# Expert rows split into rounded halves once, gathered as halves by rounded one-hot matmuls in two parts in two steps

**Trace summary.** How to read it: one execution, slowest core, us unless ns; L and a number is a source line. 1 busy time by engine, 2 the same in 40 slices (tenths; PEclk the granted TensorE clock), 3 DMA queues, 4 the chain that set the end, 5 groups by cost and what they waited for, 6 DMA issues and landing times.

```text
span 1978.7 us, 24056 instructions
## 1 busy us (share of the span) xinstructions
PE 1805.0 (91%) x10026; PEld 1536.1 (78%) x10026; DVE 1217.1 (62%) x1412; ACT 862.2 (44%) x958; POOL 21.6 (1%) x31
## 2 busy tenths in 40 slices
PE   7998887987888998959988899999999999999996
PEld 6777877687887887759677878888888888888884
DVE  2327454544775663404353578888888888888883
ACT  2322010233433332000443376666666666676662
POOL 0000000000000000000000000000000000000000
PEclk9999999999888898965989799999999999999998
DMA  5241100443244321696532388888888889898970
GB/s 209 98 170 43 43 1 1 190 174 130 100 166 152 121 103 54 264 103 220 186 149 86 128 330 345 344 332 346 341 335 343 342 335 355 330 352 327 351 288 23
DMA packets 63825, 411.03 MB, mean 208 GB/s; under 512 B 21600, under 2 KB 31840, under 8 KB 34784
## 3 DMA queue, kind: packets, MB, share of 16 engines
q1 hardware_dynamic: 41136, 390.74, 52.8%
q10 hardware_dynamic: 20016, 9.26, 2.2%
q0 software_dynamic: 2560, 9.44, 1.7%
HBM read 396.83 MB, written 12.58 MB: 207 GB/s over the span
## 4 chain that ended last, share of the span: by engine, by line
PE 85%; DVE 6%; ACT 3%; issue 2%; DMA 2%; ACTq 1%; DVEq 0%
PE ps L1084 18%; PE ps L1086 18%; PE ps L1085 18%; PE ps L1099 8%; PE ps L1110 4%; PE ps L1472 2%; PE ps L1570 2%; PE ps L1591 1%; PE ps L1511 1%; PE ps L1522 1%; PE ps L1217 1%; PE ps L1212 1%; PE ps L1354 1%; PE ps L1204 1%; PE ps L1616 1%
## 5 line engine op out<-in xcount | busy, mean ns | idle before, releaser
L2218 DVE TENSOR_TENSOR ring_rounded<-ring,arena_rounded 128x2048 fp32r<-128x2048 f32 x132 | 298.0, 2285 | 52.2 <-ACT arena_rounded L1005 51.7
L1085 PE MATMUL ps<-ring_rounded,arena_rounded 128*128 128x512 f32 x704 | 277.3, 394 | 0.0
L1084 PE MATMUL ps<-arena_rounded 128*128 128x256 f32 (+1 forms) x720 | 246.1, 342 | 16.9 <-DVE h_rounded L1924 10.7
L1005 ACT ACTIVATE arena_rounded<-ring 128x2048 fp32r<-128x2048 f32 x132 | 247.4, 1909 | 0.0
L1086 PE MATMUL ps<-arena_rounded,ring_rounded 128*128 128x256 f32 x736 | 214.4, 291 | 0.0
L1998 DVE TENSOR_TENSOR arena<-arena 128x32 f32<-128x32 f32 (+7 forms) x251 | 102.0, 449 | 128.5 <-ACT arena L689 74.3
L1084 PEld LDWEIGHTS ps<-arena_rounded 128*128 128x128 f32 x720 | 137.7, 191 | 32.8 <-issue 15.9
L1085 PEld LDWEIGHTS ps<-ring_rounded,arena_rounded 128*128 128x128 f32 x704 | 132.5, 188 | 29.6
L1086 PEld LDWEIGHTS ps<-arena_rounded,ring_rounded 128*128 128x128 f32 x736 | 146.5, 199 | 0.0
L1946 DVE TENSOR_TENSOR ring_rounded<-ring,arena_rounded 128x1024 fp32r<-128x1024 f32 x48 | 56.5, 1221 | 145.5 <-ACT arena_rounded L846 145.5
L1099 PE MATMUL ps<-h,ring 128*128 128x256 f32 x640 | 141.4, 383 | 4.6 <-DMA ring<-dense_dram 4.6
(11 more groups left out here) (354 smaller groups left out, 3754.8 us busy)
## 6 DMA issues: line engine op xcount, KB each, us to landing
ring<-moe_dram SPq DMA_DIRECT2D x88, 2048.0 KB, 7.6
ring<-moe_dram SPq DMA_DIRECT2D x88, 1024.0 KB, 7.3
ring<-dense_dram SPq DMA_DIRECT2D x31, 2048.0 KB, 7.9
ring<-ffn_dram SPq DMA_DIRECT2D x11, 3072.0 KB, 10.2
s_w<-arena POOLq DMA_DIRECT2D x16, 512.0 KB, 3.9
ring<-s_w SPq DMA_DIRECT2D x4, 2048.0 KB, 8.5
ring<-s_k SPq DMA_DIRECT2D x16, 256.0 KB, 14.0
x<-x_dram ACTq DMA_DIRECT2D x1, 1024.0 KB, 5.0
```

The lines of the kernel that those rows point to most:

```text
L1005: act.activation(high_part, words, ACT.Copy).then_inc(S("weights_high"), 1)
L1084: pe.matmul(out, rows, high_part, start=start, stop=False, skip_group_check=True)
L1085: pe.matmul(out, rows, low_part, start=False, stop=False, skip_group_check=True)
L2218: dve.tensor_tensor(rest, words, in_float32(high_part), ALU.subtract).then_inc(S("weights_low"), 1)
```

**Old kernel.**

| what | before |
|---|---|
| median of three runs | 1977.7 us |
| the profiled execution's own time | 1980.6 us |
| its span | 1978.7 us |
| PE busy (share of the span) | 1805.0 us (91%) |
| DVE busy | 1217.1 us (62%) |
| ACT busy | 862.2 us (44%) |
| chain that ended last: PE, DVE, ACT | 85%, 6%, 3% |
| gather matmuls (L1570), records | 256, median 275 ns |
| weight loads of the gather (L1570), float32 | 256, median 192 ns |
| weight loads of the up and down products (L1085), float32r | 704, median 188 ns |

**Computes.**

```python
def moe_swiglu(h, router, w13, w2):
    t = h.reshape(-1, dm)
    logits = (t @ router).astype(jnp.float32)
    top_v, top_i = lax.top_k(logits, TOP_K)            # TOP_K = 2
    top_w = jax.nn.softmax(top_v, axis=-1)
    gates = jnp.einsum('nk,nke->ne', top_w, jax.nn.one_hot(top_i, N_EXPERTS, dtype=jnp.float32))
    out = jnp.zeros(t.shape, jnp.float32)
    for e in range(N_EXPERTS):                         # 8 experts, D_FF = 2816
        out = out + gates[:, e:e + 1] * swiglu(t, w13[e], w2[e]).astype(jnp.float32)
    return out
```

**Modification.** The transposed rows are split once, on their way out of PSUM: ScalarE writes a rounded `hN_high`, VectorE the rest `hN_low`. The gather multiplies both halves by a rounded one-hot matrix, the rounded half into bank 6 and the rest into bank 7. It works in two parts of four tiles, one in step 6 and one in step 7, and ScalarE alone copies both banks to `hc` and `hc_low`. In the first expert the two parts follow one another, the second after both copies of the first. VectorE no longer subtracts after a gather.

```diff
-TURN_GATES, TAKE_SLOTS, GATHER = 4, 5, 6
+TURN_GATES, TAKE_SLOTS, GATHER = 4, 5, (6, 7)
...
-        hN = ar(0, 2048).rearrange("p (c d) -> p c d", c=2)
-        Gs = ar(2048, 256).rearrange("p (c s) -> p c s", c=2)
+        hN_high = rounded_ar(0, 2048).rearrange("p (c d) -> p c d", c=2)
+        Gs = rounded_ar(2048, 256).rearrange("p (c s) -> p c s", c=2)
...
+        hN_low = [[flat(con_rounded[:, 1:5, :]), flat(con_rounded[:, 5:9, :])], [spent[:, 1536:2048], rounded_ar(13024, 512)]]
...
             for m in range(4):
-                copy_bank(f"hN{m}", hN[:, m // 2, (m % 2) * 512:(m % 2 + 1) * 512])
-
-            def round_rows(i):
-
-                for b in range(2):
-                    act.wait_ge(S("gathered"), 2 * i + b + 1)
-                    act.activation(hc[i % 2][:, 4 * b:4 * b + 4, :].rearrange("p k c -> p (k c)"), ps[6 + b][:, :], ACT.Copy)\
+                act.wait_ge(*is_filled(f"hN{m}"))
+                act.activation(hN_high[:, m // 2, (m % 2) * 512:(m % 2 + 1) * 512], bank(f"hN{m}")[:, :], ACT.Copy).then_inc(S("rows_high"), 1)
+
+            def copy_rows(i, b):
+
+                act.wait_ge(S("gathered"), 2 * i + b + 1)
+                for part, rows in enumerate((hc[i % 2], hc_low[i % 2])):
+                    act.activation(rows[:, 4 * b:4 * b + 4, :].rearrange("p k c -> p (k c)"), ps[6 + part][:, :], ACT.Copy)\
                        .then_inc(S("gather_copied"), 1)
...
-                round_rows(EXPERTS * rnd)
+                for b in range(2):
+                    copy_rows(EXPERTS * rnd, b)
...
-            def gather(i):
-
-                pe.wait_ge(S("slots_ready"), i + 1)
-                if i >= 2:
-                    pe.wait_ge(S("moe_added"), 4 * (i - 1 if i % EXPERTS else i))
-                for b in range(2):
+            def gather(i, b):
+
+                if b == 0:
+                    pe.wait_ge(S("slots_ready"), i + 1)
+                    if i >= 2:
+                        pe.wait_ge(S("moe_added"), 4 * (i - 1 if i % EXPERTS else i))
+                else:
+                    pe.wait_ge(S("gather_copied"), 4 * i + 2)
+                for part in range(2):
                     for k in range(4):
                         for c in range(2):
-                            last = pe.matmul(ps[6 + b][:, k * P:(k + 1) * P], hN[:, c, (4 * b + k) * P:(4 * b + k + 1) * P], Gs[:, c, :],
-                                             start=(c == 0), stop=(c == 1))
-                    last.then_inc(S("gathered"), 1)
+                            rows = hN_low[c][b][:, k * P:(k + 1) * P] if part else hN_high[:, c, (4 * b + k) * P:(4 * b + k + 1) * P]
+                            last = pe.matmul(ps[6 + part][:, k * P:(k + 1) * P], rows, Gs[:, c, :], start=(c == 0), stop=(c == 1))
+                last.then_inc(S("gathered"), 1)
...
                 if step == 0:
-                    pe.wait_ge(S("gather_split"), 2 * i + 2)
+                    pe.wait_ge(S("gather_copied"), 4 * i + 4)
...
             link(ts(pl, pl, -FAR, None, ALU.add))
+            for m in range(4):
+                dve.wait_ge(S("rows_high"), m + 1)
+                dve.tensor_tensor(hN_low[m // 2][m % 2], bank(f"hN{m}")[:, :],
+                                  in_float32(hN_high[:, m // 2, (m % 2) * 512:(m % 2 + 1) * 512]), ALU.subtract).then_inc(read(f"hN{m}"), 1)
             slots = con[:, CONST_COLS["slots"], :]
...
-            def rows_rest(i):
-                for b in range(2):
-                    v = slice(4 * b, 4 * b + 4)
-                    dve.wait_ge(S("gather_copied"), 2 * i + b + 1)
-                    dve.tensor_tensor(hc_low[i % 2][:, v, :], ps[6 + b][:, :].rearrange("p (k c) -> p k c", k=4), in_float32(hc[i % 2][:, v, :]), ALU.subtract)\
-                       .then_inc(S("gather_split"), 1)
...
-                rows_rest(EXPERTS * rnd)
```

More of the change, by code:

```diff
@@ L139, in build_trunk @@
         vN, vN_rounded = sb_two_lives("vN", [P, 2, D])
-        con = sb("con", [P, N_CONST, P])
+        con, con_rounded = sb_two_lives("con", [P, N_CONST, P])
         par = sb("par", [P, N_PARAM])
@@ L1062, in experts @@
                         copy_gates(i)
-                    if t < MOE_STEPS and n == GATHER and has_next(i):
-                        round_rows(i + 1)
+                    if t < MOE_STEPS and n in GATHER and has_next(i):
+                        copy_rows(i + 1, GATHER.index(n))
             experts(0)
@@ L1584, in scatter @@
                 if has_next(i):
-                    pe.wait_ge(S("gather_split"), 2 * i + 4)
+                    pe.wait_ge(S("gather_copied"), 4 * i + 8)
                 for m in pieces:
@@ L1635, in experts @@
             def experts(rnd):
-                gather(EXPERTS * rnd)
+                for b in range(2):
+                    gather(EXPERTS * rnd, b)
                 for t, s, i, n in iterations(rnd):
@@ L1649, in experts @@
                         turn_gates(i)
-                    if t < MOE_STEPS and n == GATHER and has_next(i):
-                        gather(i + 1)
+                    if t < MOE_STEPS and n in GATHER and has_next(i):
+                        gather(i + 1, GATHER.index(n))
                 scatter(EXPERTS * rnd + EXPERTS - 1, (0, 1, 2, 3))
@@ L2319, in experts @@
                             take_slots(i + 1)
-                        if n == GATHER and has_next(i):
-                            rows_rest(i + 1)
                 add_scattered(EXPERTS * rnd + EXPERTS - 1, (0, 1, 2, 3))
```

**Effect.** The kernel needs nearly the same time, 0.35% more.

| | before | after |
|---|---|---|
| median, 22 runs each | 1985.45 us (1976.35 to 1996.16) | 1991.86 us (1981.47 to 2002.08) |
| ratio | 1 | 1.0035, 95% interval 1.0018 to 1.0052 |
| span of the profiled execution | 1978.7 us | 1994.2 us |
| PE / DVE / ACT busy | 1805.0 / 1217.1 / 862.2 us | 1815.7 / 1210.8 / 869.3 us |

The change makes the kernel slower by 0.35%: the medians are 6.4 us apart, and the ratio of 1.0035 stands for 7 us (3.6 to 10.3 us by its interval). The median before was 1977.7 us in the first three runs and is 1985.45 us over all 22: executions of one kernel lie up to 20 us apart.

A forecast was written before the change was run, and what follows sets the result against it. The prediction took TensorE to bound the expert stage, so its own gather time and the chain ahead of the first product count. It summed 2.6 + 1.4 + 1.0 = +5 us to about 1982.5 us, range 1969 to 1989.

The forecast's parts named there:

- TensorE bounds the loop: Expert stage: TensorE busy all 100 us of 100, so VectorE's two subtractions fewer and ScalarE's two copies more change nothing.
- Gathers inside the loop cost the same: Gathers in the expert loop: 32 records stay 32, limited by weight load, about 3.5 us per gather before and after.
- The rival of a saving of 12 us: Gathers: float32r records nearer 0.06 us each save 1.5 us per gather, eight save 12, ending near 1970 us; no chance given.
- that of 3.5 us more per gather: Gathers: narrow float32r matmuls as slow as a whole float32 one (0.218 us), near 2010 us; one chance in ten.
- One us for a second entry and exit per expert: Gathers inside the loop: the second entry and exit costs some 0.1 us, by seven experts 1 us.
- Four subtractions ahead of the first gather, +2.6 us: Start: VectorE's four 128x512 subtractions, 0.64 to 0.69 us each, ahead of the first one-hot matrices, +2.6 us.
- The way from the first gather to the first product, +1.4 us: First expert: 6.6 us becomes 8.0 us, from 3.4 and 1.8 for records and 1.4 twice for copies.
- the two terms that were too large: The 1.0 us for second entries and exits in the loop, and the 2.6 us for four subtractions at the start.
- The absolute time, 1982.5 us in 1969 to 1989: Whole kernel: predicted 1982.5 us, range 1969 to 1989, chances 0.22 faster, 0.26 same, 0.52 slower.
- its three terms: Whole kernel: 2.6 us for subtractions, 1.4 us for first gather to first product, 1.0 us for second entries and exits.

**Why the prediction was right in its direction and wrong in its time.**

The kernel became slower by 0.35% (0.18 to 0.52%), some 7 us, and the main cause, worth half of it, is that TensorE's clock stays at half through the first expert's gather and the first nine matmuls behind it, now that this gather is made of float32r matmuls. Where the time goes is read from a landmark that every profile has just ahead of the experts, VectorE's subtraction of the maximum from the router's logits. From there to the last addition to `x` the kernel after takes 7.34 us more, and 7.29 us of that are there when the tenth "product" starts, a product being one float32r matmul of 128x512 of the first expert's up products; the 814 us behind hold 0.05 us.

Three things make it up, each priced at the last addition by a kernel in which it alone was changed:

- The form of the first gather costs 3.6 to 3.7 us through the clock. With float32r matmuls alone, in an otherwise unchanged kernel before, the last addition came 3.73 us later; with float32 put back for the first expert alone it came 3.56 us earlier.
- The four subtractions on VectorE ahead of the first one-hot matrices cost 2.60 us when they were added alone to the kernel before.
- The second part's wait for the copies of the first costs 0.96 us, as much as came back when the second part got banks of its own and didn't wait.

The three sum to 7.1 to 7.3 us, against 7.34 us. At the tenth product the same kernels give 3.69 and 3.35, 2.76 and 1.44 us, in sum 7.6 to 7.9 us against 7.29 us: there the wait is priced too high, since without it the products came sooner but ran at half clock for longer. Each price is from one profile.

How the steps of the prediction fared:

- **TensorE bounds the loop, so that VectorE's relief and ScalarE's extra copies are worth nothing: right.** TensorE was busy for all 100 us of a 100 us stretch before and after; VectorE went from 84.4 to 83.4 us, ScalarE from 68.5 to 70.2 us.
- **Gathers inside the loop cost the same, since the weight load is the limit: right.** Records of 128 columns were 0.11 us apart in float32r as in float32. With 64 moving columns they were still 0.112 us apart, with a stationary tile of 64 columns 0.06 us. The rival of a saving of 12 us and that of 3.5 us more per gather both fall. The Trainium skill, "TensorE: Matmul & The Clock Gate", section "LDWEIGHTS (loading the stationary operand)", has the load's time go by the columns of the stationary operand; by its formula 128 of them take 107 ns, an estimate. The distance between records agrees at full clock, with 0.109 to 0.112 us; at half clock they are 0.213 us apart, and the measurement decides.
- **One us for a second entry and exit per expert: too much.** From the transposes ahead of a gather to the next product the two parts took 3.91 us, the single gather with the step behind it 3.84 us, and the loop as a whole grew by 0.05 us.
- **Four subtractions ahead of the first gather, +2.6 us: right, 2.40 us measured up to the gather.**
- **The way from the first gather to the first product, +1.4 us: this step failed.** It was priced as 16 records at half clock (3.4 us) and 16 at full clock (1.8 us), which took for granted that the clock comes back in the middle of the gather as it did before. The way grew by 3.08 us, 1.68 us more than forecast: both parts ran at half clock. The nine products behind, which the sum put at nothing, added 1.81 us, at 0.43 us each and not 0.23 us. Together 3.5 us of clock were missing from the sum; the two terms that were too large, by 1.0 and 0.2 us, hid a part of that.
- **The absolute time, 1982.5 us in 1969 to 1989, missed 1991.86 us.** As a difference the forecast was 4.8 us (its three terms sum to 5.0 us, which would be 1982.7 us) for a measured 6.4 to 7 us. Of the 9.4 us by which the time was missed, 7.75 us are the base: 1977.7 us was the median of three runs, and 22 runs have 1985.45 us. A range of 20 us had to hold both the change and a spread of 20 us between executions.

What brings the clock back is also what my first explanation of the result had wrong. By it TensorE's pause between the two parts of the gather held the clock down. It was not the pause: without one, 32 float32r records in a row over 6.8 us stayed at 0.213 us each. With float32 matmuls in the same places, pauses and all, the second part took 2.05 us and not 3.4 us. The Trainium skill says in "TensorE: Matmul & The Clock Gate", section "What's actually happening", that activity releases the throttle. These runs agree in that the clock rose only while TensorE was at work again, and rose 13.4 us sooner when its pauses were filled. But work alone didn't bring it back: in the stretch of 4 us with the first part of the float32r gather TensorE was busy for 3.65 us, and the clock stood at 0.50.

Left open is what in the form does it. The data's form alone doesn't decide it, as other rows of the same profiles show. The router's matmuls are float32 too, with 8 moving columns; here they are in the kernel after, 32 records without a gap:

```profile
1125.19 6.97 PE L1543 MATMUL ps<-router,h 128*128 128x8 f32 x32 [4.21 <-DVE h L1942]
```

The clock was 0.50 over all of them and up to the gather, in each of the eight profiles. And where the clock rose behind a float32r gather, it rose among float32r products of 512 columns. A float32r gather in which half of the matmuls moved 64 columns left the clock at half as well; no run had a float32r gather that moves more columns for each load, which would tell the two apart.

**What to carry to other kernels.**

Before a matmul's form is changed for speed, see what its spacing follows: if the load of the stationary tile sets it, as in these gathers (0.11 us with 64 as with 128 moving columns), fewer passes over few moving columns buy nothing. A stretch behind a pause is to be priced at the clock which its own new work brings, not at the clock that stood there before; and work moved from a loop in which it was hidden to the chain ahead of the loop costs its full length. For differences of a few us, measure from a common landmark in the traces, and take the base from many runs.

**What the runs showed of the hardware.**

- 32 float32r matmuls of 128 moving columns in a row, 6.8 us of gapless records, left the granted clock at half. During the same number of float32 records the full clock came back, 2.9 us behind their start with a pause of 2.6 us ahead of them and 3.7 us behind it with a pause of 5.0 us.
- 32 float32 records of 8 moving columns without a gap, over 6.97 us, didn't bring it back either.
- Float32 matmuls that nothing reads, put into TensorE's pauses, brought the first expert's tenth product forward by 5.0 us.
- Float32r matmuls with 128 stationary columns are 0.11 us apart at full clock with 64 as with 128 moving columns, and 0.213 us at half clock with 128; with 64 stationary columns they are 0.06 us apart at full clock.
